# Expert loop of a hybrid attention and MoE layer: one instruction per cast, subtraction and eviction, and four buffers per expert weight with lower parts written over them

## The chip, the core and the metric

The kernel runs on one core of a Trainium2 chip. The metric is the device time of one execution in microseconds (us), as the median of several runs. Its engines are TensorE (PE in the profile, its weight loads PEld), VectorE (DVE), ScalarE (ACT), GpSimd (POOL) and SyncE (SP), which here only issues transfers. Sixteen DMA engines carry the transfers of all queues.

## What is computed

One layer of an encoder over 512 tokens of width 1024: a mixer (gated MLP beside latent attention), then a mixture of experts. The change concerns the second half:

```python
# t: 512 tokens x 1024; 64 experts, each token goes to 8 of them
scores = sigmoid(t @ w_router)
...                                   # group-limited top 8, weights w normalized
for each expert e:
    hg = t @ w_gate[e]                # 1024 x 256
    hu = t @ w_up[e]                  # 1024 x 256
    hw = silu(hg) * hu * combine[:, e]
    routed += hw @ w_down[e]          # 256 x 1024
shared = (silu(t @ ws_gate) * (t @ ws_up)) @ ws_down
x = x + g2 * (routed + shared)
```

All inputs are float32. Each expert's weights are 3 x 1 MB, 3.15 million bytes, and each is read once.

## The kernel before

The kernel is written out engine by engine: each of the five has its own list of instructions, executed in order, and semaphores tie the lists together. There is no scheduler.

**Precision.** A product of two float32 matrices is made of three passes in TensorE's reduced float32 format (fp32r). Each operand is split: the high part is a cast by ACT (`gu_high`, `d_high`, `xeT_high`, `hwT_high`), the low part is what VectorE gets when it subtracts the high part from the whole (`gu_low`, `d_low`, `xeT_low`, `hwT_low`, all through the helper `lowered`, L1503). TensorE then multiplies high by high, high by low and low by high (L574 to L576) into one PSUM bank.

**One expert.** GpSimd gathers the expert's rows (up to 128 tokens) from `h2_rows` in DRAM into `xe` by an indirect DMA, three experts ahead. TensorE transposes them (8 transposes, L810) into two PSUM banks, ACT and VectorE split them. The gate and up weights come as two halves of the 1024 rows (`w_gu0`, `w_gu1`, 1 MB each, gate and up side by side), the down weights as `w_d`. After the 24 matmuls of gate and up, ACT takes the silu, VectorE multiplies (`hw`), TensorE transposes `hw`, both parts are made, and 12 matmuls give the output rows in two banks. VectorE evicts them times a gate vector into `oute`, and GpSimd adds them to `out` in DRAM by an indirect DMA (L530). A scatter isn't issued before the one ahead of it has landed.

**The pipeline.** In step E each engine works on three experts. TensorE: transpose `hw` of E, gate/up of E+1, transpose rows of E+2, down of E. VectorE: `hwT_low` of E, `gu_low` half 0 of E+2, `hw` of E+1, `xeT_low` of E+2, `gu_low` half 1 of E+2, output of E, `d_low` of E+1. ACT casts in the same order. The first four and last four experts are written out, the rest is a loop of four steps.

**Buffers.** `w_gu` and `w_d` have two buffers each; high and low parts have one each. SP reloads a buffer when the subtraction that reads it is done:

```python
wait(sp, gu_low_ok[half], num(E, -1))
load_gate_up(num(E), E[1] % 2, half)
```

**Ahead of the loop.** SP issues in order: weights of the shared expert's gate and up (`ws_g`, `ws_u`), the last quarter of the normalized rows (`h2`) as a store to DRAM, once VectorE has made it (`h2_ok`), then `ws_d`, and then the experts' weights. ACT waits for all four of these stores (`st_h2`) before it writes the router's sigmoid `sco`, because `sco` lies where `h2` lay. From `sco` VectorE makes the selection and the `keys`, TensorE transposes them, VectorE searches in them, and the result `src_tab` tells GpSimd which rows to gather. In between TensorE and the others do the shared expert; its sum with the residual `x_sb` is stored to `out` in four parts (`st_x`) before the first scatter.

Of the kernel before, what the change touches and what calls it, by code (L numbers as in the profile page):

```python
# [22 lines left out]
F32 = mybir.dt.float32  # L23
# [23 lines left out]
def trunk_kernel(nc, a, out):  # L47
# [31 lines left out]
    with ExitStack() as ctx:  # L79
# [11 lines left out]
        bank = [ctx.enter_context(nc.psum_tensor(f"bank{i}", [P, BANK], F32)) for i in range(8)]  # L91
# [80 lines left out]
        w_gu = [[at(f"w_gu{half}_{i}", 40 + 16 * half + 8 * i, [P, 2, HC, FF]) for i in range(2)] for half in range(2)]  # L172
        w_d = [at(f"w_d{i}", 72 + 8 * i, [P, FC, D]) for i in range(2)]
        gu_high = [at(f"gu_high{half}", kb, [P, 2, HC, FF], F32R) for half, kb in enumerate((16, 88))]
        gu_low = [at(f"gu_low{half}", kb, [P, 2, HC, FF], F32R) for half, kb in enumerate((24, 102))]
        d_high = at("d_high", 112, [P, FC, D], F32R)
        d_low = at("d_low", 120, [P, FC, D], F32R)
# [8 lines left out]
        hwT_high = at("hwT_high", 183, [P, FC, P], F32R)  # L186
        hwT_low = at("hwT_low", 184, [P, FC, P], F32R)
# [14 lines left out]
        def small(name, shape, dt=F32):  # L202
# [63 lines left out]
        (consts, dve_step, pool_step, silu_c, rs_ok, col_ok, col_mm, ada_dve, acc_ok, ada_mm, mod_ok, g1_ok,  # L266
         g2_ok, ss_ok, std_ok, h_ok, hT_tr, hT_raw, hT_ok, wsT_tr, wsT_ok, proj_mm, proj_ok) = (sem(n) for n in (
            "consts", "dve_step", "pool_step", "silu_c", "rs_ok", "col_ok", "col_mm", "ada_dve", "acc_ok", "ada_mm",
            "mod_ok", "g1_ok", "g2_ok", "ss_ok", "std_ok", "h_ok", "hT_tr", "hT_raw", "hT_ok", "wsT_tr", "wsT_ok", "proj_mm", "proj_ok"))
        (stats_ok, vstats_ok, vstd_ok, lstd_ok, lrstd_ok, latn_ok, latT_tr, latT_ok, v_ok, gate_mm, gate_ok, kpe_ok, up_mm, up_ok, sq_ok,  # L270
         ssq_ok, qstd_ok, ang_ok, trig_ok, qk_ok, qkT_tr, qkT_ok) = (sem(n) for n in (
            "stats_ok", "vstats_ok", "vstd_ok", "lstd_ok", "lrstd_ok", "latn_ok", "latT_tr", "latT_ok", "v_ok", "gate_mm", "gate_ok", "kpe_ok",
            "up_mm", "up_ok", "sq_ok", "ssq_ok", "qstd_ok", "ang_ok", "trig_ok", "qk_ok", "qkT_tr", "qkT_ok"))
        (s_mm, nmax_ok, exp_ok, pT_tr, pT_ok, av_mm, o_ok, mix_v, oss_ok, ostd_ok, orstd_ok, mix_ok, mixT_tr, out_mm,
         x1_ok, ss2_ok, std2_ok, h2_ok, st_h2, h2T_tr, h2T_ok, rt_mm, sco_ok, selm_ok, pos_mm, lmat_ok, list_mm,
         list_ok) = (sem(n) for n in (
            "s_mm", "nmax_ok", "exp_ok", "pT_tr", "pT_ok", "av_mm", "o_ok", "mix_v", "oss_ok", "ostd_ok", "orstd_ok", "mix_ok",
# [1395 lines left out]
```

## Time and profile before

| | us |
|---|---|
| median of 3 runs | 1078.32 |
| lowest and highest run | 1072.11 and 1082.28 |
| span of the profiled execution, first to last instruction | 1060.5 |
| TensorE busy | 953.4 (90%) |
| VectorE busy | 880.5 (83%) |
| ScalarE busy | 611.8 (58%) |
| GpSimd busy | 273.5 (26%) |

The span is that of a profiled execution and leaves out what lies before its first instruction and after its last one; no separate time is recorded for that execution. It is 17.8 us below the median of the runs. In rows of the profile, L is a line of the kernel, `out<-in` are the tiles written and read, and a bracket at the end of a row tells how long the engine was idle before it and what ended that.

### The profile page before, as it was taken

The page shows a single profiled execution, that of the slowest core. Times are in us where ns is not written, and L with a number is a line of the kernel's source. Part 1 is how long each engine was busy: PE and PEld are TensorE (multiplying, and loading weights), DVE is VectorE, ACT ScalarE, POOL GpSimd, SP SyncE. Part 2 cuts the span into 40 slices and gives each one's busy share as a digit, 9 for nine tenths or more (in the row PEclk, how much of TensorE's full clock was granted, in tenths as well). Part 3 has the DMA queues.
Part 4 walks back from the last instruction along what each step waited for, and adds up shares of the span by engine and source line. Part 5 has one row for each costly group of instructions (what it writes and reads, how often), then busy time and mean ns, then how long its engine had stood idle before and what let it go on. Part 6 is the DMA issues. An engine that isn't in the chain of part 4 may idle for free.

```text
span 1060.5 us, 14279 instructions
## 1 busy us (share of the span) xinstructions
PE 953.4 (90%) x4323; PEld 744.9 (70%) x4324; DVE 880.5 (83%) x1276; ACT 611.8 (58%) x961; POOL 273.5 (26%) x181
## 2 busy tenths in 40 slices
PE   1899999997999889999999999999998999899895
PEld 1654665876887568777778777787776777777773
DVE  4887775354548779999999999999998999999994
ACT  4215443554022157777777777776776777777672
POOL 1000205400000103242433423343333233333231
PEclk9899999588998999999999999999999999999998
DMA  9995222000044488999999999999999999999982
GB/s 351 396 381 206 80 79 109 1 1 1 40 178 184 132 308 286 368 368 340 342 357 344 370 352 342 361 349 359 322 345 353 314 345 365 360 359 352 358 290 48
DMA packets 93682, 286.27 MB, mean 270 GB/s; under 512 B 19497, under 2 KB 20009, under 8 KB 92753
## 3 DMA queue, kind: packets, MB, share of 16 engines
q1 hardware_dynamic: 71424, 248.04, 62.5%
q0 software_dynamic: 19056, 36.89, 13.9%
q10 hardware_dynamic: 3168, 0.94, 0.4%
q8 instruction: 16, 0.26, 0.1%
q14 instruction: 18, 0.14, 0.0%
HBM read 282.50 MB, written 37.88 MB: 302 GB/s over the span
## 4 chain that ended last, share of the span: by engine, by line
DMA 43%; PE 33%; DVE 11%; issue 8%; ACT 3%; POOL 1%; POOLq 0%; SPq 0%; DVEq 0%; ACTq 0%
DMA out<-oute,src_tab 31%; PE bank L613 9%; DMA xe<-h_rows,src_tab 6%; DMA w_gu<-in_w_exp_up 5%; PE bank L574 4%; PE bank L576 4%; PE bank L575 4%; DVE gu_low L1503 4%; PE bank L698 2%; PE bank L777 2%; PE bank L715 2%; DVE oute L1539 2%; POOL out L530 1%; DMA x_sb<-in_x 1%; PE bank L794 1%
## 5 line engine op out<-in xcount | busy, mean ns | idle before, releaser
L1503 DVE TENSOR_TENSOR gu_low<-w_gu,gu_high 128x1024 fp32r<-128x1024 f32 x256 | 301.6, 1221 | 9.7 <-ACT gu_high L1115 5.4
L1115 ACT CAST gu_high<-w_gu 128x1024 fp32r<-128x1024 f32 x256 | 256.7, 1055 | 76.4 <-PE bank L576 49.7
L530 POOL DMA_INDIRECT out<-oute,src_tab x64 | 133.2, 2081 | 426.7 <-DMA out<-oute,src_tab 291.1
L574 PE MATMUL bank<-gu_high,xeT_high 128*128 128x512 f32 x512 | 208.4, 407 | 4.5 <-DVE xeT_low L1503 4.2
L576 PE MATMUL bank<-gu_high,xeT_low 128*128 128x512 f32 x512 | 202.1, 395 | 0.0
L575 PE MATMUL bank<-gu_low,xeT_high 128*128 128x512 f32 x512 | 201.8, 394 | 0.0
L1503 DVE TENSOR_TENSOR d_low<-w_d,d_high 128x1024 fp32r<-128x1024 f32 x128 | 150.6, 1220 | 0.0
L1121 ACT CAST d_high<-w_d 128x1024 fp32r<-128x1024 f32 x128 | 128.3, 1056 | 12.9 <-PE bank L576 12.0
L574 PEld LDWEIGHTS bank<-gu_high,xeT_high 128*128 128x128 f32 x512 | 97.0, 189 | 26.3 <-issue 3.9
L574 PE MATMUL bank<-d_high,hwT_high 128*128 128x512 f32 x256 | 109.2, 427 | 6.7 <-DVE hwT_low L1503 6.5
L524 POOL DMA_INDIRECT xe<-h_rows,src_tab x64 | 100.6, 1571 | 53.2 <-DVE src_tab L1575 27.8
L576 PEld LDWEIGHTS bank<-gu_high,xeT_low 128*128 128x128 f32 x512 | 96.6, 189 | 22.4
L575 PEld LDWEIGHTS bank<-gu_low,xeT_high 128*128 128x128 f32 x512 | 96.9, 189 | 19.8 <-issue 0.2
L810 PE MATMUL bank<-ident,xe 128*128 128x128 f32 x512 | 70.8, 281 | 40.5 <-DMA xe<-h_rows,src_tab 38.4
L810 PEld LDWEIGHTS bank<-ident,xe 128*128 128x128 f32 x512 | 63.5, 192 | 58.7 <-issue 54.3
L576 PE MATMUL bank<-d_high,hwT_low 128*128 128x512 f32 x256 | 104.0, 406 | 0.0
L575 PE MATMUL bank<-d_low,hwT_high 128*128 128x512 f32 x256 | 102.9, 402 | 0.0
L1503 DVE TENSOR_TENSOR xeT_low<-bank,xeT_high 128x512 fp32r<-128x512 f32 x128 | 82.3, 685 | 21.4 <-ACT xeT_high L1131 20.2
L1131 ACT CAST xeT_high<-bank 128x512 fp32r<-128x512 f32 x128 | 68.8, 590 | 52.1 <-PE bank L810 50.0
L1539 DVE TENSOR_TENSOR oute<-bank,mod_rows 128x512 f32<-128x512 f32 x128 | 82.2, 685 | 8.6 <-PE bank L576 8.6
L574 PEld LDWEIGHTS bank<-d_high,hwT_high 128*128 128x128 f32 x256 | 50.3, 196 | 16.0 <-DVE d_low L1503 4.6
L576 PEld LDWEIGHTS bank<-d_high,hwT_low 128*128 128x128 f32 x256 | 49.7, 194 | 11.6
(283 smaller groups left out, 1277.1 us busy)
## 6 DMA issues: line engine op xcount, KB each, us to landing
w_gu<-in_w_exp_gate SPq DMA_DIRECT2D x128, 512.0 KB
w_gu<-in_w_exp_up SPq DMA_DIRECT2D x128, 512.0 KB
w_d<-in_w_exp_down SPq DMA_DIRECT2D x128, 512.0 KB
ada_w<-in_w_ada SPq DMA_DIRECT2D x8, 2048.0 KB
first_w<-in_w_ada SPq DMA_DIRECT2D x3, 2048.0 KB, 22.9
w_out_sb<-in_w_out SPq DMA_DIRECT2D x2, 2048.0 KB, 7.3
w_lat_sb<-in_w_in SPq DMA_DIRECT2D x1, 2688.0 KB, 23.2
x_sb<-in_x SPq DMA_DIRECT2D x1, 2048.0 KB, 13.7
```

Of the source, the lines that this page charges most:

```text
L524: pool.indirect_dma_start(xe[i][:], None, h2_dram, bass.IndirectOffsetOnAxis(ap=rows, axis=0), bounds_check=last_row, oob_is_err=False).th ...
L530: pool.indirect_dma_start(out_rows, bass.IndirectOffsetOnAxis(ap=rows, axis=0), oute[i][:], None, bounds_check=last_row, oob_is_err=False, ...
L574: pe.matmul(dst, xh, wh, start=start, stop=False)
L575: pe.matmul(dst, xh, wl, start=False, stop=False)
L576: return pe.matmul(dst, xl, wh, start=False, stop=stop)
L613: last = pe.matmul(bank[2 + i % 4][:, 0:n1 - n0], hT[:, c, t * P:(t + 1) * P], w[:, c, n0:n1], start=(c == 0), stop=(c == C - 1))
L810: last = pe.transpose(bank[c // 4][:, c % 4 * P:(c % 4 + 1) * P], xe[b][:, c:D:C], ident[:])
L1115: act.copy(gu_high[half][:, m], w_gu[half][i][:, m]).then_inc(gu_high_ok[half], 1)
L1121: act.copy(d_high[:, m], w_d[i][:, m]).then_inc(d_high_ok, 1)
L1131: act.copy(xeT_high[i][:, m * HC:(m + 1) * HC, :], bank[m][:].rearrange("p (c n) -> p c n", c=HC)).then_inc(xe_high_ok, 1)
L1503: return dve.tensor_tensor(low, whole, high.bitcast(F32), ALU.subtract)
L1539: last = dve.tensor_tensor(oute[i][:, cols], bank[4 + m][:], mod[:, GATE2, cols], ALU.mult)
```

## The change

It does four things.

1. Where ACT or VectorE worked through a tile in two halves, one instruction now does all of it: the casts `gu_high` and `d_high` (128x2048 in place of two 128x1024), `xeT_high` and the subtraction `xeT_low` (128x1024 in place of two 128x512, over two PSUM banks that are now one tensor, `twin`), the subtractions `gu_low` and `d_low`, and the output's eviction.
2. The low part is written over the loaded weights: `gu_low` and `d_low` name the same memory as `w_gu` and `w_d`. What the old low tiles held, and memory of tiles that are done by then (the residual's `x_sb`, the shared weights' `ws_d`), gives four buffers per weight in place of two.
3. SP may reload a buffer when the matmuls that read its low part are done, and it does so for four experts ahead. So the first three experts load at once, as far as their memory is free: expert 2's down weights wait for the shared expert's last gate/up matmuls (`sgu_mm`), expert 3's gate/up for the stored residual (`st_x`).
4. The store of the last quarter of `h2` and the load of `ws_d` now stand in SP's step of expert 2. Several semaphores for square roots and reciprocals are merged into `std_ok` and `rstd_ok`, with the counts that belong to each event.

```diff
+        GU_AT = ((40, 48, 24, 0), (56, 64, 102, 8))
+        D_AT = (72, 80, 120, 175.5)
...
-            sp.wait_ge(h2_ok, T)
-            sp.dma_start(h2_dram[(T - 1) * P:T * P, 0:D], h2[:, T - 1]).then_inc(st_h2, 16)
-            sp.dma_start(ws_d[:], a["w_sh_down"][0].rearrange("(p c) n -> p c n", c=FC)).then_inc(ld["wsd"], 16)
...
             def down_step(E):
-                wait(sp, d_low_ok, num(E, -1))
+                wait(sp, d_mm, num(E, -3))
                 apart(sp, "sp")
-                load_down(num(E), E[1] % 2)
+                load_down(num(E), E[1] % 4)
 
             def step(E):
+                if unrolled(E, 2):
+                    sp.wait_ge(h2_ok, T)
+                    sp.dma_start(h2_dram[(T - 1) * P:T * P, 0:D], h2[:, T - 1]).then_inc(st_h2, 16)
+                    sp.dma_start(ws_d[:], a["w_sh_down"][0].rearrange("(p c) n -> p c n", c=FC)).then_inc(ld["wsd"], 16)
+                if unrolled(E, 3):
+                    sp.wait_ge(sgu_mm, T)
+                    down_step((None, 2))
+                    sp.wait_ge(st_x, 16 * T)
+                    sp.wait_ge(sd_mm, T)
                 for half in range(2):
-                    wait(sp, gu_low_ok[half], num(E, -1))
+                    wait(sp, (gu_mm0, gu_mm)[half], num(E, -3))
                     apart(sp, "sp")
-                    load_gate_up(num(E), E[1] % 2, half)
-                if not (E[0] is None and E[1] == 0):
+                    load_gate_up(num(E), E[1] % 4, half)
+                if not (unrolled(E, 0) or unrolled(E, 3)):
                     down_step(after(E, -1))
...
             def gate_up_low(half, i, n):
-                wait(dve, (gu_mm0, gu_mm)[half], n)
-                for m in range(2):
-                    dve.wait_ge(gu_high_ok[half], times(n, 2) + (m + 1))
-                    last = lowered(gu_low[half][:, m], w_gu[half][i][:, m], gu_high[half][:, m])
-                last.then_inc(gu_low_ok[half], 1)
+                dve.wait_ge(gu_high_ok[half], n + 1)
+                lowered(gu_low[half][i][:], w_gu[half][i][:], gu_high[half][:]).then_inc(gu_low_ok[half], 1)
...
             def rows_high(i, n):
                 act.wait_ge(xeT_tr, n + 1)
-                for m in range(2):
-                    act.copy(xeT_high[i][:, m * HC:(m + 1) * HC, :], bank[m][:].rearrange("p (c n) -> p c n", c=HC)).then_inc(xe_high_ok, 1)
+                act.copy(xeT_high[i][:], twin[0][:].rearrange("p (c n) -> p c n", c=C)).then_inc(xe_high_ok, 1)
...
-                for m in range(2):
-                    cols = slice(m * BANK, (m + 1) * BANK)
-                    last = dve.tensor_tensor(oute[i][:, cols], bank[4 + m][:], mod[:, GATE2, cols], ALU.mult)
-                last.then_inc(oute_ok, 1)
+                dve.tensor_tensor(oute[i][:], twin[2][:], mod[:, GATE2], ALU.mult).then_inc(oute_ok, 1)
```

On SP's queue ahead of the expert loop, just behind the loads of `ws_g` and `ws_u`, this stood before (`h_rows` is the store of normalized rows; in a name like `w_gu_0_138` the digit tells the buffer):

```order
L428 DMA h_rows<-h_sb 128x1024 [waits h2_ok]
L429 DMA ws_d<-in_w_sh_down 128x2048
L435 DMA w_gu_0_138<-in_w_exp_gate 128x1024
L435 DMA w_gu_0_138<-in_w_exp_up 128x1024
L435 DMA w_gu_0_140<-in_w_exp_gate 128x1024
L435 DMA w_gu_0_140<-in_w_exp_up 128x1024
L435 DMA w_gu_1_139<-in_w_exp_gate 128x1024
L435 DMA w_gu_1_139<-in_w_exp_up 128x1024
L435 DMA w_gu_1_141<-in_w_exp_gate 128x1024
L435 DMA w_gu_1_141<-in_w_exp_up 128x1024
L440 DMA w_d_142<-in_w_exp_down 128x1024 x2
L435 DMA w_gu_0_138<-in_w_exp_gate 128x1024 [waits gu_low0_ok]
```

And now:

```order
L437 DMA w_gu_0_138<-in_w_exp_gate 128x1024
L437 DMA w_gu_0_138<-in_w_exp_up 128x1024
L437 DMA w_gu_0_142<-in_w_exp_gate 128x1024
L437 DMA w_gu_0_142<-in_w_exp_up 128x1024
L437 DMA w_gu_1_139<-in_w_exp_gate 128x1024
L437 DMA w_gu_1_139<-in_w_exp_up 128x1024
L437 DMA w_gu_1_143<-in_w_exp_gate 128x1024
L437 DMA w_gu_1_143<-in_w_exp_up 128x1024
L442 DMA w_d_146<-in_w_exp_down 128x1024 x2
L452 DMA h_rows<-h_sb 128x1024 [waits h2_ok]
L453 DMA ws_d<-in_w_sh_down 128x2048
L437 DMA w_gu_2_140<-in_w_exp_gate 128x1024
```

The store and `ws_d` moved behind the weights of experts 0 and 1, and expert 2's weights follow them without a wait.

One step of the expert loop on VectorE, before:

```order
L1503 TENSOR_TENSOR hwT_low<-bank,hwT_high 128x256 [waits hwT_high_ok,d_mm]
L1503 TENSOR_TENSOR gu_low_146<-w_gu_0_138,gu_high_144 128x1024 [waits gu_high0_ok,gu_mm0]
L1503 TENSOR_TENSOR gu_low_146<-w_gu_0_138,gu_high_144 128x1024 [waits gu_high0_ok]
L1527 SCALAR_TENSOR_TENSOR hw_159<-bank,slots_222,sgate_157 128x256 [waits hwT_tr,silu_ok]
L1503 TENSOR_TENSOR xeT_low_176<-bank,xeT_high_175 128x512 [waits xe_high_ok,gu_mm]
L1503 TENSOR_TENSOR xeT_low_176<-bank,xeT_high_175 128x512 [waits xe_high_ok]
L1503 TENSOR_TENSOR gu_low_147<-w_gu_0_140,gu_high_145 128x1024 [waits gu_high1_ok,gu_mm]
L1503 TENSOR_TENSOR gu_low_147<-w_gu_0_140,gu_high_145 128x1024 [waits gu_high1_ok]
L1539 TENSOR_TENSOR oute_150<-bank,mod_rows 128x512 [waits st_y,d_mm]
L1539 TENSOR_TENSOR oute_150<-bank,mod_rows 128x512
L1503 TENSOR_TENSOR d_low<-w_d_143,d_high 128x1024 [waits d_high_ok,d_mm]
L1503 TENSOR_TENSOR d_low<-w_d_143,d_high 128x1024 [waits d_high_ok]
```

The same step now:

```order
L1511 TENSOR_TENSOR hwT_low<-bank,hwT_high 128x256 [waits hwT_high_ok,d_mm]
L1511 TENSOR_TENSOR gu_low_2_152<-w_gu_2_140,gu_high_162 128x2048 [waits gu_high0_ok]
L1528 SCALAR_TENSOR_TENSOR hw_174<-bank,slots_237,sgate_172 128x256 [waits hwT_tr,silu_ok]
L1511 TENSOR_TENSOR xeT_low_191<-bank,xeT_high_190 128x1024 [waits xe_high_ok,gu_mm]
L1511 TENSOR_TENSOR gu_low_2_156<-w_gu_2_144,gu_high_163 128x2048 [waits gu_high1_ok]
L1538 TENSOR_TENSOR oute_165<-bank,mod_rows 128x1024 [waits st_y,d_mm]
L1511 TENSOR_TENSOR d_low_159<-w_d_147,d_high 128x2048 [waits d_high_ok]
```

Twelve instructions became seven, in the same order; each subtraction now waits for the whole cast.

## Rows read from the trace of the kernel before

**Rows 1.** The page: the span, and share of 16 DMA engines by queue.

```profile
span 1060.5 us, 14279 instructions
...
q1 hardware_dynamic: 71424, 248.04, 62.5%
q0 software_dynamic: 19056, 36.89, 13.9%
```

**Rows 2.** Order of time on GpSimd: first and last scatter.

```profile
399.29 1.79 POOL L530 DMA_INDIRECT out<-oute,src_tab  x1 [17.68 <-DVE oute L1539]
...
1054.64 1.55 POOL L530 DMA_INDIRECT out<-oute,src_tab  x1 [6.87 <-DVE oute L1539]
```

**Rows 3.** Windows (us): busy time and instructions by engine, clock, DMA share, GB/s.

```profile
330.00:360.00 30.00, 27.10 (x111) 19.16 (x110) 23.03 (x61) 1.40 (x4) 2.10 (x2) 0.89 0.08 23
360.00:410.00 50.00, 41.76 (x179) 31.64 (x179) 41.27 (x65) 25.19 (x40) 8.13 (x8) 0.97 0.83 286
410.00:1020.00 610.00, 567.95 (x2678) 462.53 (x2676) 584.50 (x700) 445.26 (x641) 216.97 (x117) 0.99 1.00 351
```

**Rows 4.** Order of time on VectorE: half 0 of two experts that follow each other.

```profile
850.10 2.35 DVE L1503 TENSOR_TENSOR gu_low<-w_gu,gu_high 128x1024 fp32r<-128x1024 f32 x2
...
860.03 2.35 DVE L1503 TENSOR_TENSOR gu_low<-w_gu,gu_high 128x1024 fp32r<-128x1024 f32 x2
```

**Rows 5.** Waits, 500 to 1000 us: total us, times, longest.

```profile
POOL out L530 <- DMA out<-oute,src_tab: 223.0, 34, 8.3
...
PE bank L810 <- DMA xe<-h_rows,src_tab: 31.2, 24, 3.2
...
ACT gu_high L1115 <- DMA w_gu<-in_w_exp_up: 16.5, 7, 3.0
DVE xeT_low L1503 <- ACT xeT_high L1131: 13.3, 17, 2.8
```

**Rows 6.** Groups by form, 500 to 1000 us (busy, mean ns); below, order of time.

```profile
L1503 DVE TENSOR_TENSOR gu_low<-w_gu,gu_high 128x1024 fp32r<-128x1024 f32 x192 | 226.3, 1221 | 4.4 <-ACT gu_high L1115 1.3
L1503 DVE TENSOR_TENSOR xeT_low<-bank,xeT_high 128x512 fp32r<-128x512 f32 x94 | 60.4, 685 | 14.4 <-ACT xeT_high L1131 13.3 <-issue 1.2
...
702.42 0.61 SPq L435 DMA_DIRECT2D w_gu<-in_w_exp_up  x1
703.48 0.49 PE L574 MATMUL bank<-gu_high,xeT_high 128*128 128x512 f32 x1
...
709.20 1.13 PE L810 MATMUL bank<-ident,xe 128*128 128x128 f32 x8
...
710.37 1.08 ACT L1131 CAST xeT_high<-bank 128x512 fp32r<-128x512 f32 x2 [0.68 <-PE bank L810]
711.33 2.01 ACT L1115 CAST gu_high<-w_gu 128x1024 fp32r<-128x1024 f32 x2
...
716.50 2.01 ACT L1115 CAST gu_high<-w_gu 128x1024 fp32r<-128x1024 f32 x2 [1.01 <-PE bank L576]
```

**Rows 7.** Order of time ahead of the loop, on SP's queue and ACT.

```profile
311.04 0.33 SPq L428 DMA_DIRECT2D h_rows<-h_sb  x1
...
315.07 1.28 ACT L1096 ACT_TABLE_LOAD   x1 [1.63 <-DMA h_rows<-h_sb]
316.37 0.38 ACT L1096 ACTIVATE sco<-bank 128x256 f32<-128x256 f32 x1
...
325.10 1.99 ACT L1115 CAST gu_high<-w_gu 128x1024 fp32r<-128x1024 f32 x2 [0.50 <-DMA w_gu<-in_w_exp_up]
...
360.44 0.33 SPq L435 DMA_DIRECT2D w_gu<-in_w_exp_gate  x1
```

**Rows 8.** Order of time: keys, their transposes, and the gather after the stored residual.

```profile
325.32 0.43 DVE L1466 TENSOR_TENSOR keys<-selm,backward 128x256 f32<-128x256 f32 x1
...
330.00 0.38 PE L853 MATMUL bank<-ident,keys 128*128 128x128 f32 x2
...
380.56 1.04 POOL L524 DMA_INDIRECT xe<-h_rows,src_tab  x1 [3.16 <-DMA out<-x_sb]
```

More of the change, by code:

```diff
@@ L89, in sem @@
             return ctx.enter_context(nc.semaphore(name))
-        bank = [ctx.enter_context(nc.psum_tensor(f"bank{i}", [P, BANK], F32)) for i in range(8)]
+        twin = [ctx.enter_context(nc.psum_tensor(f"bank{i}", [P, 2 * BANK], F32)) for i in range(4)]
+        bank = [twin[i // 2][:, i % 2 * BANK:(i % 2 + 1) * BANK] for i in range(8)]
         x = at("x_sb", 0, [P, T, D])
@@ L283, in trunk_kernel @@
             "sgu_mm", "ssilu_ok", "shw_ok", "shT_tr", "shT_ok", "sd_mm", "sh_ok"))
-        ld_gu = [[sem(f"ld_gu{half}_{i}") for i in range(2)] for half in range(2)]
-        ld_d = [sem("ld_d0"), sem("ld_d1")]
+        ld_gu = [[sem(f"ld_gu{half}_{i}") for i in range(4)] for half in range(2)]
+        ld_d = [sem(f"ld_d{i}") for i in range(4)]
         ld_xe = [sem(f"ld_xe{i}") for i in range(4)]
@@ L299, in num @@
             return r + d if m is None else m * 4 + (r + d)
-        def pairs(E, d=0):
-            m, r = E
-            return r // 2 + 1 + d if m is None else m * 2 + (r // 2 + 1 + d)
         def fours(E):
@@ L319, in first, with unrolled @@
             return E[0] is None and E[1] == 0
+        def unrolled(E, r):
+            return E[0] is None and E[1] == r
         def wait(eng, s, value):
@@ L374, in trunk_kernel @@
         NI = T * H
-        EXTRA0 = NE // 2
+        EXTRA0 = NE // 4
         HW = HC // 2
@@ L828, in hidden_T, with down @@
                 last.then_inc(hwT_tr, 1)
-            def down(n):
+            def down(slot, n):
                 pe.wait_ge(d_low_ok, n + 1)
@@ L897, in step @@
                     rows_T_of(after(E, 2))
-                down(num(E))
+                down(E[1] % 4, num(E))
             every_expert(pe, step)
@@ L1143, in gate_up_high_of @@
             def gate_up_high_of(half, E):
-                gate_up_high(half, E[1] % 2, times(pairs(E), 32), num(E))
+                gate_up_high(half, E[1] % 4, times(fours(E), 32), num(E))
             def down_high_of(E):
-                down_high(E[1] % 2, times(pairs(E), 16 * FC), num(E))
+                down_high(E[1] % 4, times(fours(E), 16 * FC), num(E))
             def rows_high_of(E):
@@ L1536, in out_copy @@
                 wait(dve, st_y, stores)
-                for m in range(2):
-                    cols = slice(m * BANK, (m + 1) * BANK)
-                    last = dve.tensor_tensor(oute[i][:, cols], bank[4 + m][:], mod[:, GATE2, cols], ALU.mult)
-                last.then_inc(oute_ok, 1)
+                dve.tensor_tensor(oute[i][:], twin[2][:], mod[:, GATE2], ALU.mult).then_inc(oute_ok, 1)
             def gate_up_low_of(half, E):
-                gate_up_low(half, E[1] % 2, num(E))
+                gate_up_low(half, E[1] % 4, num(E))
             def rows_low_of(E):
```

109 lines of the change are left out of this document (53 added, 56 removed).

## Prediction, made before the changed kernel had run

> **What bounds the kernel now.** I read the page's spans and queues first, then a table of windows, then the waits and the order of time on the engines that wait. The span is 1060.5 us [rows 1]. Nearly two thirds of it is the expert loop: the first expert's rows are scattered at 399.29 us and the last one's at 1054.64 us [rows 2], so one expert takes (1054.64 - 399.29) / 63 = 10.40 us. Three resources could set that pace.
>
> VectorE looks like the bound: its busy time is 584.5 of 610 us between 410 and 1020 us, 96% [rows 3]. In stretches where nothing disturbs it, the first subtraction of one expert starts at 850.10 and that of the next at 860.03 us [rows 4]: 9.93 us, all of it filled. But 9.93 is not 10.40. In the same 610 us the 16 DMA engines have a busy share of 1.00 at 351 GB/s [rows 3]. I check this against the work per expert. The weight queue (q1) took 62.5% of 1060.5 us for 248.04 MB, which is 2.67 us per MB. An expert's weights are 6 transfers of 512 KB, 3.15 MB, so 8.4 us. The gather and scatter queue (q0) took 13.9%, 147 us, over 64 experts: 2.3 us each. Together 10.7 us per expert [rows 1], against a pace of 10.40. The transfers alone fill the loop. VectorE follows a little behind, and TensorE (568 of 610 us) behind that.
>
> The waits say the same. GpSimd waits 223.0 us in 500 us for the scatter before to land, ACT's cast waits 16.5 us for weights, TensorE 31.2 us for gathered rows [rows 5]. VectorE itself waits 13.3 us, for the cast of rows that came late.
>
> The stretch before the loop matters as much. From 330 to 360 us the DMA engines are idle (share 0.08), from 360 to 410 us they are at 0.83 [rows 3]: that is free time for weights, but the chain of routing steps that leads to the first expert runs through it.
>
> **The change, part by part.**
>
> *One instruction for a pair, on VectorE.* A 128x1024 subtraction takes 1221 ns, a 128x512 one 685 ns [rows 6]: 1.047 ns per column and 149 ns fixed, so one of 2048 columns takes 2.29 us. The pair takes 2.35 us from start to end [rows 4], because the second starts before the first has ended. So a merged pair saves 0.06 us, not 0.15. With five pairs per expert (two gate/up halves, down, rows, output) that is 0.3 us, at most 19 us in 64 experts if VectorE were the bound. The Trainium skill, in "VectorE: DVE Perf Modes", section on the TRN2 errata, says that a large tile pays the fixed cost once and many small ones pay it each, with (N+151) cycles at 0.96 GHz for a float32 tensor_tensor; by that rule alone the sum would be 5 x 0.157 x 64 = 50 us (an estimate from that page). The pair's row speaks against that size.
>
> *The same on ACT.* The pair of casts takes 2.00 us [rows 6]; merged, hardly less. The cost: the subtraction could start when the first half was cast, 1.05 us in, and now waits for the whole. In an undisturbed step this closes a ring over two experts: from the end of the rows' transposes (709.20 + 1.13 = 710.33 us) to the end of the cast of half 1 (711.33 + 2.01 = 713.34), 3.0 us; from there VectorE's whole step to its next rows' subtraction, 9.93 - 0.3 = 9.6; then TensorE from the start of gate/up (703.48) to the end of the transposes, 6.85 [rows 6]. That is 19.5, so 9.75 us per expert, not 9.6. The merged instructions thus could give 0.2 us per expert. Under a DMA pace of 10.40 they give nothing; the cover is the 0.5 us per expert by which DMA is later than VectorE.
>
> *Four buffers per weight in the loop.* Before, the load for an expert two ahead is issued when a subtraction has read the buffer: 702.42 us, needed by the cast at 716.50 us, 14 us later [rows 6]. Now a buffer is freed by the matmul that reads the overwritten half, but four experts ahead: some 30 us of lead. This removes late landings (16.5 us of ACT's waits), but moves no byte less, and a full set of DMA engines can't be filled further. So the pace stays: 0 us, between -2 and +5 (scatters queue behind more weights; they already do so in every cycle).
>
> *Shared counters.* Square roots and reciprocals now count on one semaphore each, and every wait asks for the same event as before: 0.
>
> *The order on SP's queue ahead of the loop.* This is the part with a price. Before, the last store of the normalized rows (h_rows, 0.5 MB) goes out at 311.04 us, behind ws_g and ws_u only, and has landed at 315.07, where ACT's table load waits for it; the router's sigmoid starts at 316.37 [rows 7]. Now experts 0 and 1 (8 transfers of gate/up) and the down weights of expert 0 (2) stand ahead of that store: 10 x 0.524 = 5.24 MB. They wait for nothing. Rates: from 315.07 to 325.10 us, where the second half of gate/up lands, 1.05 + 2.10 = 3.15 MB came, 314 GB/s [rows 7]: 16.7 us for 5.24 MB. Full engines at 2.67 us per MB [rows 1] give 14.0. I take 14.5, nearer to the second, since nothing else is queued there. The sigmoid has no slack: the table load takes the 1.3 us up to it. Behind it VectorE's keys start at 325.32 us and TensorE transposes them only at 330.00 us, when its shared matmuls are done [rows 8]; 330.00 - 325.75 = 4.25 us of slack. So TensorE, and with it the chain of searches, indices, gathers and shared expert, is 14.5 - 4.25 = **10.2 us** late (9.7 to 12.4). Behind this store there also wait ws_d (needed some 20 us later, no cost) and GpSimd's gathers (later still).
>
> In the Trainium skill, "DMA: Bandwidth & Descriptors", section "Queues, rings and completion order", each DMA engine consumes a queue's descriptors in ring order, but later ones may complete earlier. The rows agree with the first half: the store took 4.0 us behind two shared weights, though it is the smallest. If the store could overtake, the sum would lose this whole term.
>
> *Prologue.* In the first two experts VectorE waits for casts, so the lost halves cost: +1 us (0 to 3). Together the first scatter comes **11 us** later.
>
> *Prefetch in the idle time.* Expert 2's gate/up and expert 1's down (3.15 MB, 8.4 us of all engines) now load before 345 us and not from 360.44 us on [rows 7]. But expert 3's buffer is the residual's, x_sb, so its load waits until the residual is stored: 380.56 us before [rows 8], now 392. DMA work done from 330 to 410 us: before 0.08 x 30 + 0.83 x 50 = 43.9 us [rows 3]. Now: 1 us of tail, 8.4 prefetched, 2.8 for expert 2's down, 5.6 for the residual (2.1 MB at 2.67), 2 for three gathers, and 18 from 392 on: 38 us. DMA is **6 us** behind.
>
> **The sum.** Two clocks run: DMA, 6 us behind and full to the end, and the chain of first expert to last, 11 us behind at the same pace. If DMA alone decided, the span would be 1066.5; if the start decided, 1071.5. At first three experts are on hand, so compute can catch up part; I take +8. The merged instructions and the lead give nothing on top. Against its own span: 1060.5 + 8 = 1068.5. The three runs have their median at 1078.32, 17.8 above this span; I put the same on top: 1086.3, rounded to **1086**.
>
> **The rivals.**
>
> *The loop gets faster.* If DMA's share of 1.00 were only queueing, waits and jitter would make up the 0.47 us between 9.93 and 10.40, and four buffers with merged instructions would bring 9.75: 63 x 0.65 = 41 us less, and 11 later at the start: 1048. For it: VectorE at 96%, late weights, and steps of 9.93 us that do occur. Against it: 10.7 us of transfer work per expert. Chance 0.20.
>
> *No delay at the front.* If the store isn't held up, or the routing chain has slack that I don't see, prefetch counts alone: 8.4 us of DMA work moved into idle time, 1078.3 - 8 = 1070. Against it: the sigmoid starts at the very end of the table load behind that store. Chance 0.08.
>
> *Slower.* Scatter and gather share the engines with the weights, and the next scatter isn't issued before the last has landed [rows 5]. If a deeper queue of weights lengthens each landing by 0.5 us, the scatters' chain sets 10.9 us per expert: 63 x 0.5 = 31 us, with the start 1078.3 + 11 + 31 = 1120. It decides from the point where weights outstanding are more than now at every scatter; against it, the share is 1.00 already. Chance 0.14, most of it with half that size.
>
> **How the numbers follow.** The forecast case (0.58) spans 1080 to 1094: 6 less a few by DMA alone, 12.5 + 3 at the start. To leave out no more than 2 in 10 the range must reach into the faster rival in part (the loop gains only some of it) and into the slower one: 1057 to 1104. A measurement of this kernel can tell some 1%, 10.8 us. Slower by more (over 1089.1): 0.20 from the forecast case, whose centre is close, and 0.13 of the slower rival, 0.33. Faster by more (under 1067.5): 0.19 of the faster rival and 0.02 of the second, 0.21. Within: 0.46.
>
> **What would show it.** The store's landing near 329 us and the sigmoid near 331; keys transposed near 340; first scatter near 410; DMA share 1.00 again from about 392 us, pace 10.3 to 10.5 per expert; subtractions of 2.29 and casts near 1.97 us; VectorE's share lower, at 92 to 94%, with its idle time before rows and gate/up half 1. A pace under 10.1 with DMA share under 0.97 would prove the main step wrong; a sigmoid at 316 the front one.

## The result, and the profile after

In 20 runs each the changed kernel has a median of 1079.01 us (1066.58 to 1098.32), the kernel before 1065.93 us (1060.27 to 1087.93). The ratio is 1.0117, 95% interval 1.008 to 1.0153, so the change costs about 12.5 us. The profiled run of the changed kernel took 1079.09 us, 1.9 us more than its span. In some executions of any kernel here the chip grants a lower clock, for some per cent more time; ratios leave these out, but the profiles of `store_behind`, `pairs_kept`, `merge_act`, `gu_pairs`, `less_before` and `pairs_store_first` are of that kind, with late first scatters, and only their loops are read. One profile doesn't tell small differences in pace: `store_behind`, whose loop is that of the kernel before, has (1090.32 - 425.75) / 63 = 10.55 us per expert beside 10.40.

The page of the changed kernel (span, queues), its windows (busy us and instructions of PE, PEld, DVE, ACT, POOL, then clock, DMA share, GB/s), and the scatters in order of time:

```profile
span 1077.2 us, 13333 instructions
...
q1 hardware_dynamic: 71424, 248.04, 61.2%
q0 software_dynamic: 19056, 36.89, 14.0%
```

```profile
330.00:360.00 30.00, 22.91 (x80) 16.69 (x81) 24.34 (x78) 3.53 (x7) 2.05 (x4) 0.72 0.14 53
360.00:410.00 50.00, 40.45 (x162) 29.86 (x161) 36.58 (x51) 16.58 (x20) 7.94 (x9) 0.93 0.69 246
410.00:1020.00 610.00, 569.65 (x2653) 461.12 (x2652) 560.27 (x404) 428.64 (x404) 235.69 (x116) 0.98 0.99 348
```

```profile
387.71 1.52 POOL L535 DMA_INDIRECT xe<-h_rows,src_tab  x1 [3.16 <-DMA out<-x_sb]
408.92 3.71 POOL L541 DMA_INDIRECT out<-oute,src_tab  x1 [19.70 <-DVE oute L1538]
...
1071.47 1.55 POOL L541 DMA_INDIRECT out<-oute,src_tab  x1 [6.24 <-DVE oute L1538]
```

Two things stand against [rows 2, 3]. The first scatter comes at 408.92 in place of 399.29 us. And the pace is (1071.47 - 408.92) / 63 = 10.52 us per expert in place of 10.40. Together +16.8 us of span. VectorE does 24 us less work in the same 610 us, and the kernel is still no faster in the loop.

The front, in order of time on SP's queue, ACT, VectorE and TensorE:

```profile
301.65 0.33 SPq L431 DMA_DIRECT2D ws_g<-in_w_sh_gate  x1
...
308.61 1.05 SPq L452 DMA_DIRECT2D h_rows<-h_sb  x1
...
325.31 1.28 ACT L1107 ACT_TABLE_LOAD   x1 [15.36 <-DMA h_rows<-h_sb]
326.60 0.39 ACT L1107 ACTIVATE sco<-bank 128x256 f32<-128x256 f32 x1
...
335.55 0.42 DVE L1474 TENSOR_TENSOR keys<-selm,backward 128x256 f32<-128x256 f32 x1
336.03 0.69 PE L864 MATMUL bank<-ident,keys 128*128 128x128 f32 x2 [9.36 <-DVE keys L1474]
```

The store is issued at 308.61 us and lands at 325.31, 16.7 us later, where it took 4.0 [rows 7]. Before, the keys were ready 4.25 us before TensorE came to them [rows 8]; now TensorE waits 9.36 us for them.

The waits from 500 to 1000 us (total us, times, longest) and the groups by form:

```profile
POOL out L541 <- DMA out<-oute,src_tab: 191.6, 31, 7.5
PEld bank L821 <- DMA xe<-h_rows,src_tab: 45.0, 36, 3.5
PE bank L821 <- DMA xe<-h_rows,src_tab: 29.5, 25, 3.1
DVE xeT_low L1511 <- ACT xeT_high L1139: 20.8, 22, 3.2
DVE gu_low L1511 <- ACT gu_high L1125: 17.6, 38, 0.5
```

```profile
L1511 DVE TENSOR_TENSOR gu_low<-w_gu,gu_high 128x2048 fp32r<-128x2048 f32 x96 | 219.4, 2286 | 17.9 <-ACT gu_high L1125 17.6
L541 POOL DMA_INDIRECT out<-oute,src_tab x47 | 117.8, 2506 | 289.4 <-DMA out<-oute,src_tab 191.6 <-DVE oute L1538 90.0 <-issue 7.8
```

Against [rows 5]: ACT's 16.5 us for late weights are gone, as four buffers should do. New are 17.6 us of VectorE ahead of `gu_low`, in 38 short waits for the cast (0.03 us per expert before, 0.37 now), and its wait for rows has grown from 13.3 to 20.8 us.

### The profile page after: what moved, and what is told of

It is laid out like the page before. It is cut to its first block, busy times and chain, and to the rows that moved or that the text cites. A ratio compares the mean times of both kernels' runs of the same rounds, so it can differ in the third digit from the quotient of the medians.

```text
span 1077.2 us, 13333 instructions
## 1 busy us (share of the span) xinstructions
PE 962.4 (89%) x4323; PEld 750.3 (70%) x4324; DVE 861.2 (80%) x956; ACT 598.2 (56%) x705; POOL 300.6 (28%) x181
## 4 chain that ended last, share of the span: by engine, by line
DMA 39%; PE 34%; issue 9%; DVE 7%; ACT 5%; POOL 4%; SPq 1%; POOLq 0%; DVEq 0%; ACTq 0%
DMA out<-oute,src_tab 24%; DMA xe<-h_rows,src_tab 13%; PE bank L624 9%; PE bank L585 4%; PE bank L586 4%; PE bank L587 4%; POOL out L541 4%; ACT gu_high L1125 3%; PE bank L709 2%; PE bank L821 2%; DVE oute L1538 2%; PE bank L726 2%; DMA h_rows<-h_sb 2%; PE bank L805 1%; DMA x_sb<-in_x 1%
## 5 line engine op out<-in xcount | busy, mean ns | idle before, releaser
L1511 DVE TENSOR_TENSOR gu_low<-w_gu,gu_high 128x2048 fp32r<-128x2048 f32 x128 | 292.6, 2286 | 27.7 <-ACT gu_high L1125 27.3
L1125 ACT CAST gu_high<-w_gu 128x2048 fp32r<-128x2048 f32 x128 | 244.8, 1913 | 65.9 <-PE bank L587 65.9
L541 POOL DMA_INDIRECT out<-oute,src_tab x64 | 160.4, 2507 | 409.3 <-DMA out<-oute,src_tab 249.1
L1511 DVE TENSOR_TENSOR d_low<-w_d,d_high 128x2048 fp32r<-128x2048 f32 x64 | 146.0, 2282 | 2.0 <-ACT d_high L1130 2.0
L1130 ACT CAST d_high<-w_d 128x2048 fp32r<-128x2048 f32 x64 | 122.5, 1914 | 17.3 <-PE bank L587 17.1
L585 PE MATMUL bank<-d_high,hwT_high 128*128 128x512 f32 x256 | 111.4, 435 | 7.9 <-DVE hwT_low L1511 7.9
L821 PE MATMUL bank<-ident,xe 128*128 128x128 f32 x512 | 74.6, 290 | 39.9 <-DMA xe<-h_rows,src_tab 39.4
L1511 DVE TENSOR_TENSOR xeT_low<-bank,xeT_high 128x1024 fp32r<-128x1024 f32 x64 | 78.1, 1220 | 27.7 <-ACT xeT_high L1139 27.0
L1139 ACT CAST xeT_high<-bank 128x1024 fp32r<-128x1024 f32 x64 | 65.0, 1016 | 55.0 <-PE bank L821 55.0
L1538 DVE TENSOR_TENSOR oute<-bank,mod_rows 128x1024 f32<-128x1024 f32 x64 | 77.9, 1217 | 10.6 <-PE bank L587 10.6
L585 PEld LDWEIGHTS bank<-d_high,hwT_high 128*128 128x128 f32 x256 | 51.4, 201 | 17.6 <-DVE d_low L1511 5.1
```

What stands on the lines that cost most here:

```text
L541: pool.indirect_dma_start(out_rows, bass.IndirectOffsetOnAxis(ap=rows, axis=0), oute[i][:], None, bounds_check=last_row, oob_is_err=False, ...
L585: pe.matmul(dst, xh, wh, start=start, stop=False)
L821: last = pe.transpose(bank[c // 4][:, c % 4 * P:(c % 4 + 1) * P], xe[b][:, c:D:C], ident[:])
L1125: act.copy(gu_high[half][:], w_gu[half][i][:]).then_inc(gu_high_ok[half], 1)
L1130: act.copy(d_high[:], w_d[i][:]).then_inc(d_high_ok, 1)
L1139: act.copy(xeT_high[i][:], twin[0][:].rearrange("p (c n) -> p c n", c=C)).then_inc(xe_high_ok, 1)
```

## The experiments

Each ratio is against the kernel before on the same chip. "Before" is the kernel before, "after" the changed one.

### The store's place, both ways

`store_first` is the changed kernel with the store and `ws_d` issued ahead of the experts' weights; `store_behind` is the kernel before with the same lines moved the other way, behind experts 0 and 1. The edit of `store_first`:

```diff
+            sp.wait_ge(h2_ok, T)
+            sp.dma_start(h2_dram[(T - 1) * P:T * P, 0:D], h2[:, T - 1]).then_inc(st_h2, 16)
+            sp.dma_start(ws_d[:], a["w_sh_down"][0].rearrange("(p c) n -> p c n", c=FC)).then_inc(ld["wsd"], 16)
...
-                if unrolled(E, 2):
-                    sp.wait_ge(h2_ok, T)
-                    sp.dma_start(h2_dram[(T - 1) * P:T * P, 0:D], h2[:, T - 1]).then_inc(st_h2, 16)
-                    sp.dma_start(ws_d[:], a["w_sh_down"][0].rearrange("(p c) n -> p c n", c=FC)).then_inc(ld["wsd"], 16)
```

> The changed kernel, with the store of the last quarter of the normalized rows and the load of ws_d put back ahead of all expert weights on SP's queue; merged instructions, four buffers and the early loads of experts 1 and 2 stay. Theory (the store's place costs the 12 us; in the loop DMA sets the pace): the sigmoid comes some 14 us earlier against ws_g than in the changed kernel, the keys' transposes 9.5 us earlier, and the ratio to the kernel before is 0.993 to 1.001, since 8.4 us of weights now load in idle time. Rival (the loss is in the loop: merged instructions give up the overlap of halves and hold up the scatters, 10.52 against 10.40 us per expert): the store's place is worth little, ratio 1.005 to 1.011.

> The kernel before, with one thing changed: the same store and the load of ws_d stand behind the weights of experts 0 and 1. Theory: the sigmoid is 14 us later, the keys' transposes 9 to 10 us, and the time goes up by about that, ratio 1.007 to 1.012. Rival (the loop is the place of the loss): ratio 0.999 to 1.003.

`store_first`: ratio 1.0055 (1.0005 to 1.0105). `store_behind`: 1.0159 (1.0068 to 1.0251). Neither came out as the theory had it: `store_first` lies in the range of the rival, and `store_behind` above both, though its interval covers the theory's range. (The medians of all runs of `store_first` and of the kernel before are 1064.88 and 1065.96 us, so the 0.5% is at the edge of what can be told.) In order of time, `store_first`:

```profile
305.18 0.33 SPq L433 DMA_DIRECT2D h_rows<-h_sb  x1
...
310.48 0.38 ACT L1106 ACTIVATE sco<-bank 128x256 f32<-128x256 f32 x1
...
395.93 3.71 POOL L540 DMA_INDIRECT out<-oute,src_tab  x1 [19.69 <-DVE oute L1537]
```

The sigmoid is back to 5.3 us behind the store's issue (5.3 in [rows 7] too) and the first scatter comes 13.0 us earlier than in the changed kernel. From the store's issue to the first scatter it takes 90.75 us here and 399.29 - 311.04 = 88.25 before: 2.5 us more, which is what merging costs in the prologue (`merged_only` below, with the order on the queue unchanged: 2.7). So the traces bear out the theory for the front and the rival for the loop, where `store_first` still has (1059.00 - 395.93) / 63 = 10.52 us per expert. By the ratios the store's place is worth 7 to 17 us in these two pairs, and 20 in the pair with halves below; by the trace, 13.

### Merged or in halves, two or four buffers

`merged_only` puts all merged casts, subtractions and evictions into the kernel before; `pairs_kept` undoes them in the changed kernel. The core of the edit:

```diff
-                for m in range(2):
-                    dve.wait_ge(gu_high_ok[half], times(n, 2) + (m + 1))
-                    last = lowered(gu_low[half][:, m], w_gu[half][i][:, m], gu_high[half][:, m])
-                last.then_inc(gu_low_ok[half], 1)
+                dve.wait_ge(gu_high_ok[half], n + 1)
+                lowered(gu_low[half][:], w_gu[half][i][:], gu_high[half][:]).then_inc(gu_low_ok[half], 1)
```

> The kernel before, with the merged instructions alone; two buffers, separate low tiles and the old order on SP's queue. Theory: pace by DMA, no gain and a cost in the first two experts only, ratio 0.999 to 1.003. Rival: 0.12 us per expert, 7 us, plus the first experts, ratio 1.006 to 1.010.

> The changed kernel, with all casts, subtractions and evictions in pairs of halves as before; four buffers, lower parts written over the weights and the new order on SP's queue stay. Theory: DMA sets the pace of the loop, so the pairs change little: 1 to 3 us less than the changed kernel, from the first two experts; ratio to before 1.007 to 1.012. Rival (merged instructions cost 0.12 us per expert): 7 us less than the changed kernel, ratio 1.003 to 1.006, and the scatter's issue on GpSimd back from 2.5 to 2.1 us.

`merged_only`: ratio 1.0362 (1.0257 to 1.0468), pace 10.79. `pairs_kept`: 0.999 (0.9928 to 1.0053), pace 10.18. Both are outside both expectations: merging costs about three times the rival's 0.12 us per expert. (By the spans of the two profiles `merged_only` is 26.9 us longer than the kernel before, 2.5%; the ratio may be somewhat high.) So with two buffers merging costs 0.39 us per expert, with four 0.34; and four buffers gain 0.22 to 0.27. Both terms stood at zero in the prediction. First and last scatter and the window of `merged_only`, then of `pairs_kept`:

```profile
401.98 1.65 POOL L531 DMA_INDIRECT out<-oute,src_tab  x1 [19.79 <-DVE oute L1530]
...
1081.55 1.55 POOL L531 DMA_INDIRECT out<-oute,src_tab  x1 [6.32 <-DVE oute L1530]
```

```profile
410.00:1020.00 610.00, 559.03 (x2598) 452.44 (x2596) 550.36 (x395) 420.69 (x395) 217.72 (x112) 0.98 0.99 340
```

```profile
420.25 1.78 POOL L541 DMA_INDIRECT out<-oute,src_tab  x1 [17.62 <-DVE oute L1548]
...
1061.59 1.55 POOL L541 DMA_INDIRECT out<-oute,src_tab  x1 [6.86 <-DVE oute L1548]
```

```profile
410.00:1020.00 610.00, 576.92 (x2740) 469.57 (x2739) 592.77 (x716) 453.79 (x657) 230.28 (x118) 0.99 1.01 359
```

With a share of 0.99 the engines move 340 GB/s, with 1.01 359. So a share of one did not mean that no more would pass.

### Which half of the merging costs

`merge_act` merges only ACT's casts (VectorE's halves both wait for the whole cast), `merge_dve` only VectorE's work (it waits for both halves of the cast). `gu_pairs` merges all but gate and up. The line of `merge_act`, then two of `merge_dve`:

```diff
+                act.copy(gu_high[half][:], w_gu[half][i][:]).then_inc(gu_high_ok[half], 1)
...
+                dve.wait_ge(gu_high_ok[half], times(n, 2) + 2)
+                lowered(gu_low[half][:], w_gu[half][i][:], gu_high[half][:]).then_inc(gu_low_ok[half], 1)
```

> The kernel before (two buffers, the store in its old place), in which only ACT's casts of gu, d and rows are merged; VectorE still subtracts in halves, and both halves wait for the whole cast. All casts and subtractions merged, this kernel's pace was 10.79 us per expert in place of 10.40, +24 us. Theory A, lost overlap of cast and subtraction: the cost comes with the merged casts, since the first half can't be subtracted while the second is cast: pace 10.7 to 10.8, +18 to +25 us, ratio 1.017 to 1.024 (if clocks and transfers go as before). Theory B, long VectorE instructions keep GpSimd from writing the scatters' and gathers' descriptors: VectorE's instructions are as short as before, so pace 10.4 to 10.5, ratio 1.00 to 1.005, the scatter's issue 2.1 us as before.

> The kernel before, in which only VectorE's subtractions and evictions are merged; ACT casts in halves. A subtraction needs both casts, so it waits for the whole pair here too, and TensorE gets the rows' low part in one piece. Theory A: the same lost overlap as with merged casts, so the two kernels with half of the merging cost the same, each +18 to +25 us (the costs don't add). Theory B: only this one is slow, pace 10.7 to 10.8, with a scatter issue of 2.4 us in place of 2.1.

> The kernel before with the casts and subtractions of d and rows and the output's eviction merged, but gate and up in halves as before. With everything merged VectorE idled 1.01 us per expert between 500 and 1000 us (before 0.42), of that 0.48 ahead of gu_low for its cast (before 0.03) and 0.54 ahead of xeT_low for rows (before 0.28). If the lost overlap of cast and subtraction of gate and up is the cost, it goes: pace 10.3 to 10.4, ratio 0.995 to 1.003. If long VectorE instructions as such are the cost, d_low, rows and output still are long: pace 10.55 to 10.65, ratio 1.010 to 1.016.

`merge_act`: 1.0074 (1.0027 to 1.0122). `merge_dve`: 1.0387 (1.0321 to 1.0453), pace 11.05. `gu_pairs`: 1.0018 (0.9964 to 1.0072). Neither theory came out whole. With gate and up in halves the cost is gone by the ratio, although the other VectorE instructions are long: for A. The pace in the profile of `gu_pairs`, (1081.34 - 415.48) / 63 = 10.57, lies where the other theory had it; but `store_behind`, with all in halves, has 10.55. But A wanted the first two alike, and they are 3% apart: the merged casts alone cost 8 us, the merged subtractions 41. The waits of `merge_dve`, 500 to 1000 us, and its scatters' group:

```profile
DVE xeT_low L1504 <- ACT xeT_high L1132: 36.3, 25, 4.1
ACT slots L1127 <- DMA xe<-h_rows,src_tab: 33.3, 25, 3.1
DVE gu_low L1504 <- ACT gu_high L1116: 24.1, 40, 0.7
```

```profile
L531 POOL DMA_INDIRECT out<-oute,src_tab x45 | 112.5, 2501 | 306.1 <-DMA out<-oute,src_tab 214.6 <-DVE oute L1533 84.0 <-issue 7.5
```

Per expert VectorE idles 0.54 us for the overlap and 0.81 for late rows, 1.37 in all; before it was 0.42. The rows are the larger part, and nothing in the edit touches the gather.

### The transfers relieved

`less_before` and `less_merged` cut the down weights' load in the kernel before and in `merged_only` (`part` holds in three of four steps of the loop, where the product then uses stale columns, which leaves the times readable but the output wrong):

```diff
-                    sp.dma_start(w_d[i][:, j], src[:, j]).then_inc(ld_d[i], 16)
+                    n1 = 64 if part else D
+                    sp.dma_start(w_d[i][:, j, 0:n1], src[:, j, 0:n1]).then_inc(ld_d[i], 16)
```

> The kernel before, in which three of four steps of the loop load 64 of the 1024 columns of each half of an expert's down weights; the rest of the tile is what an earlier expert left. That is 0.74 MB less per expert on average, 2.0 us of all DMA engines by 2.67 us per MB. The prediction's reading (the transfers set the pace of 10.40): pace falls to VectorE's 9.93, 61 x 0.47 = 28 us less, ratio 0.974. If waits and jitter of the engines set it: pace stays above 10.2, ratio 0.99 to 1.

> The same cut of the down weights' load in the kernel before with all casts, subtractions and evictions merged (full load: 10.79 us per expert). If the cost of merging comes about only beside full transfers, pace falls below the relieved kernel before, to 9.6 to 9.75, ratio 0.96. If it is the lost overlap of cast and subtraction by itself (theory A), pace stays 0.3 to 0.4 above the relieved kernel before, near 10.3, ratio 0.99 to 1.0.

`less_before`: 0.9869 (0.9818 to 0.9919), DMA share 0.91. `less_merged` has no interval, only two runs that can be compared, 1046.07 and 1050.25 us, beside 1044.45 to 1049.46 of `less_before`; as far as these tell, merging then costs nothing (the paces are 10.17 and 10.24), a result between the two expectations. The gain in `less_before` is half of what the DMA theory asked for. VectorE leaves little room for more: it is busy for 487.92 of the 500 us from 500 to 1000, at 10.24 per expert 10.0 us of work, so it is the next bound, and not at 9.93. So the transfers bounded the loop only loosely.

### The gather one expert earlier

The waits pointed to the rows. In `merged_only`, the waits from 500 to 1000 us, then in order of time:

```profile
POOL out L531 <- DMA out<-oute,src_tab: 243.1, 37, 7.6
POOL out L531 <- DVE oute L1530: 57.0, 9, 8.2
...
DVE xeT_low L1501 <- ACT xeT_high L1129: 25.0, 23, 4.5
```

```profile
712.69 1.22 DVE L1530 TENSOR_TENSOR oute<-bank,mod_rows 128x1024 f32<-128x1024 f32 x1
...
714.76 2.80 POOL L531 DMA_INDIRECT out<-oute,src_tab  x1 [6.39 <-DVE oute L1530]
...
715.97 1.04 PE L811 MATMUL bank<-ident,xe 128*128 128x128 f32 x8
...
716.36 2.28 DVE L1501 TENSOR_TENSOR gu_low<-w_gu,gu_high 128x2048 fp32r<-128x2048 f32 x1
...
717.87 1.68 POOL L525 DMA_INDIRECT xe<-h_rows,src_tab  x1 [0.31 <-issue]
...
722.28 1.22 DVE L1530 TENSOR_TENSOR oute<-bank,mod_rows 128x1024 f32<-128x1024 f32 x1
...
725.95 2.28 DVE L1501 TENSOR_TENSOR gu_low<-w_gu,gu_high 128x2048 fp32r<-128x2048 f32 x1
...
726.87 1.16 PE L811 MATMUL bank<-ident,xe 128*128 128x128 f32 x8 [0.90 <-DMA xe<-h_rows,src_tab]
```

Two undisturbed subtractions are 9.59 us apart: merging does shorten VectorE's step, from 9.93 [rows 4]. But this ring goes around: output done at 713.91, scatter issued, then the gather at 717.87, its rows there at 726.87 (9.0 us later), transposed, cast, subtracted, and the output of that step done 7.5 us behind the transposes' start (723.50 - 715.97, a step earlier). 12.96 + 7.53 = 20.5 us over two experts, 10.25 each. That is longer than either VectorE step. The gather is issued "three experts ahead", yet only one step before its rows are needed.

In most steps another wait ends later than this ring's. A scatter waits for the output and for the landing of the scatter ahead of it, and the gather stands behind it. Over the whole loop of `merged_only` the landing came last ahead of 49 scatters, which went out 10.89 us after the one before on average, and the output ahead of 12 (10.24 us). In the kernel before it was 44 (10.69 us) and 17 (9.53 us). So a gather is held up by the output or, more often, by the landing. `merged_early` issues each gather for one expert further on; the four row buffers allow it:

```diff
-                g = e + 3
+                g = e + 4
...
-                        pool.wait_ge(xeT_tr, e)
-                        pool.wait_ge(w_ok, e)
+                    pool.wait_ge(xeT_tr, e + 1)
+                    pool.wait_ge(w_ok, e + 1)
```

> The kernel before with everything merged, and one thing more: GpSimd issues each gather one place earlier, ahead of the scatter of its step and so ahead of the wait for the scatter before it, in the same four row buffers. If late rows carry a part of the merging's cost, VectorE's wait ahead of xeT_low falls from 0.54 to about 0.1 us per expert and the pace from 10.79 to 10.35 to 10.5, ratio 1.01 in place of 1.036. If the gather is late because the engines are full and not because of its place, or the lost overlap alone counts, pace stays at 10.7 to 10.8, ratio 1.03 or more.

`merged_early`: 0.9877 (0.982 to 0.9934), from 1.0362 without it; pace 10.37. The pace came out as expected, the ratio better than expected, and more than the spans of the two profiles show (1087.4 to 1058.2 us, 2.7%, beside 4.9 points). Its waits, 500 to 1000 us, and window:

```profile
ACT gu_high L1115 <- DMA w_gu<-in_w_exp_up: 91.0, 52, 3.9
DVE gu_low L1501 <- ACT gu_high L1115: 35.7, 36, 2.7
DVE xeT_low L1501 <- ACT xeT_high L1129: 0.2, 1, 0.2
```

```profile
410.00:1020.00 610.00, 575.15 (x2692) 465.78 (x2691) 566.02 (x409) 427.83 (x411) 237.37 (x117) 0.99 1.00 352
```

VectorE's wait for rows fell from 25.0 to 0.2 us. Now ACT waits 91.0 us for weights: with the late rows gone, two buffers and the transfers are what is late. This shows that the gather's place behind the scatter carries the cost. It doesn't tell which of the scatter's two waits does, since the gather now stands ahead of both; and no run let a scatter go out before the one ahead had landed. Even in the fastest kernel below 41 of 63 scatters went out on that landing, 10.08 us apart, at a pace of 10.09, so whether the scatters' own chain sets the pace there is an open rival.

### The parts that gain, together

`pairs_store_first` is `pairs_kept` with the store in its old place, and `pairs_first_early` has the earlier gather as well.

> The changed kernel with the two parts undone that cost: halves in place of merged instructions, and the store and ws_d in their old place. What stays is four buffers per weight. From the single parts: pace 10.18 to 10.25 in place of 10.40, first scatter near 397 us, so 10 to 14 us under the kernel before, ratio 0.987 to 0.991. If the gain of four buffers came from the late start alone (more weights on hand when the loop begins), the ratio is 0.996 to 1.002.

> The kernel with four buffers, halves and the store first, and with gathers one place earlier. VectorE's idle time with four buffers and halves was 0.24 us per expert, near all of it ahead of the rows' subtraction. If the gather's place makes that wait, pace 10.0 to 10.1 and ratio 0.978 to 0.983; if not, as without it.

`pairs_store_first`: 0.9802 (0.9735 to 0.9869), better than expected, with the expected pace (10.25). `pairs_first_early`: 0.9723 (0.9669 to 0.9776), 1039.45 us median beside 1067.24, faster than both kernels; its pace is 10.09, as expected. The two intervals overlap, so the step between them, 0.8 points, isn't clear of noise. The window of `pairs_first_early`:

```profile
410.00:1020.00 610.00, 584.76 (x2756) 478.36 (x2754) 594.98 (x720) 453.05 (x656) 254.76 (x117) 1.00 0.99 347
```

VectorE is busy for 98% of it, and its waits for rows are gone from the list of waits. A merged version with both was not run.

## Why the prediction was right or wrong

The range (1057 to 1104) held the result, 1079.0 against 1086; the forecast case's own band, 1080 to 1094, missed it by 1 us. The span was to grow by 8 us and grew by 16.7. Several terms missed, and partly cancelled, so that the total lay in the range was luck in part: a cost of merging and a gain of four buffers, both put at nothing, stand against each other, and the addend of 17.8 us was wrong and made the forecast 12 us too long.

**The front: right.** Store 14.5 us later behind 5.24 MB: 13.7 by the trace, counted from the issue of `ws_g` (3.5 us earlier here). Keys' transposes 10.2: 9.5. First scatter 11: 13.1, of which the prologue took 2.5 in place of 1. DMA work from 330 to 410 us 38: 0.14 x 30 + 0.69 x 50 = 38.7. The experiments with the store's place confirm the cause in both directions. The store took 16.7 us from issue to landing, behind ten transfers that had been issued ahead of it. The Trainium skill's "DMA: Bandwidth & Descriptors", section "Queues, rings and completion order", has descriptors consumed in ring order; by that rule, the trace agrees.

**"Under a DMA pace of 10.40 they give nothing": this step failed.** It took the DMA share of 1.00 for a bound and the 0.5 us between VectorE's and the DMA's pace for cover. The sum of 10.7 us of transfer work per expert was no lower bound: it is above the 10.40 of the kernel that it was read from, and `pairs_first_early` moves the same bytes per expert in 10.09; a share of 0.98 carried 332 GB/s in `merge_dve` and one of 1.01 carried 359 in `pairs_kept`. What bound in its place was the late gather, behind the output (a ring of 10.25 us in the rows of `merged_only`) or behind the landing of the scatter before; the prediction did not write this ring down; its own ring started at the transposes and left out where the rows come from. Its rows showed it: TensorE's 31.2 us for rows were the largest wait of a computing engine for a transfer [rows 5].

What merging costs when rows are late, worked out from rows: in halves the output of a step is done one rows' cast and half a weights' cast behind the transposes, then 2.35 + 1.28: 1.08 + 1.05 + 3.63 = 5.8 us. Merged, 1.02 + 1.91 + 2.28 + 1.22 = 6.4. In `merge_dve`, 1.08 + 2.01 + 2.28 + 1.22 = 6.6. That is 0.3 to 0.4 us per expert around a ring of two. To it comes the scatter's issue ahead of the gather, 2.13 us mean before, 2.36 in `merged_only` and 2.50 in `merge_dve`, up to 0.2 us per expert. Sum 0.45 and 0.6; by the paces it was 0.39 and 0.65. `merge_act` should have cost 0.4 by this and cost 0.1 by its ratio (its profile's pace of 10.67 is 0.12 above `store_behind`'s), so the account isn't complete. That the gather's place carries the cost is shown by `merged_early`, and the part of the overlap by `gu_pairs`; the split into these terms is only argued, and the share of the scatter's issue too, since no run changed it alone.

**Five pairs save 0.3 us on VectorE: right, and no gain.** Undisturbed steps are 9.59 in place of 9.93, and a pair of 2.35 us became one of 2.28, 0.07 less. The Trainium skill, "VectorE: DVE Perf Modes", section on the TRN2 errata, would give 0.157 us for each pair by the fixed cost (an estimate from that page); the rows don't bear that size out.

**"So the pace stays: 0 us" for four buffers: this term was mis-sized.** It gained 0.22 us per expert, 14 us by the paces; by ratio 2 to 3%. "Moves no byte less" is true of the whole kernel, not of the loop: between first and last scatter 220.9 MB were moved before, 217.3 to 218.7 with four buffers (655.4 us x 337 GB/s; 662.6 x 328; 641.3 x 341). 2.2 to 3.6 MB at 337 GB/s are 6 to 11 us, which had moved ahead of the first scatter (which is also later in both). The prediction had DMA 6 us behind there. The rest may be the late weights (16.5 us of ACT's waits in 500) that it counted as worth nothing.

**The sum.** Taking the ratios apart: merging +27 us (1.0055 against 0.9802), four buffers -21, the store's place +7. These are steps of one chain, so they add up to the measured +13 by construction; they come from different chips, and other steps give other sizes (from `merged_only` merging is +39, and the four buffers after it -33). By the traces' paces and starts the same three are +21, -14 and +10 to 13, in sum +17 to +20 beside 16.7 of span.

**17.8 us on top of the span: wrong.** A run of the changed kernel takes 1.7 to 1.9 us more than its span. The median of three runs was high for this kernel (1078.32; of twenty, 1065.93), and the profiled execution an ordinary one. Against 1065.93 the prediction's +8 reads 1074.

**The rivals.** The faster loop was half right: waits that can be removed made 0.31 of the 0.47 us between 9.93 and 10.40, as `pairs_first_early` shows with 10.09; but merged instructions were no part of it. The slower rival had the right chain, scatter and gather on GpSimd, and the wrong cause: four buffers did not lengthen the scatters' landings (median 9.8 us in `merged_only` with two, 9.4 in the changed kernel, 9.2 in `pairs_kept`). "No delay at the front" is refuted by the 16.7 us that the store took.

## What to carry to other kernels

Merge two instructions into one only where nobody waits for the first of them: here 0.07 us of fixed cost was bought with a whole cast's wait on a path that had little slack. Before taking a busy share of one for a bound, follow the longest round of waits, from an indirect gather's issue to the work that releases the next one, and count in which step it is really issued; moving it one expert ahead, in buffers that were there, took back the whole cost of merging, while with halves and four buffers its 0.8 points are not clear of noise. A small store that a serial chain waits for belongs ahead of bulk prefetches on the same queue.

## What the runs showed of the hardware

A busy share of 0.98 to 1.01 of the DMA engines went with anything from 332 to 359 GB/s of the same traffic.

The issue of one scatter of 128 rows on GpSimd is not a fixed cost. The tile `oute` in `merged_only`, 500 to 1000 us (ns min/median/max, and us from issue to landing):

```profile
L531 POOL DMA_INDIRECT out<-oute,src_tab x47: 1582/2332/3642, 503.8 to 998.7; - x47
...
DMA to landing us min/median/max: 7.8/9.8/11.6
```

It took 1.58 us at best and 3.64 at worst. What sets it can be read off VectorE:

```profile
704.79 0.42 DVE L1501 TENSOR_TENSOR hwT_low<-bank,hwT_high 128x256 fp32r<-128x256 f32 x1
...
705.12 1.58 POOL L531 DMA_INDIRECT out<-oute,src_tab  x1 [7.02 <-DMA out<-oute,src_tab]
705.13 2.32 DVE L1501 TENSOR_TENSOR gu_low<-w_gu,gu_high 128x2048 fp32r<-128x2048 f32 x1
...
713.82 2.28 DVE L1501 TENSOR_TENSOR d_low<-w_d,d_high 128x2048 fp32r<-128x2048 f32 x1
```

The scatter at 714.76 above fell into a subtraction of `d_low` that ended at 716.10, 1.34 us later, and took 2.80 = 1.34 + 1.46 us. The one at 705.12 began when VectorE was at `hwT_low`, whose one input is in PSUM, and took 1.58. From 440 to 1040 us in `merged_only` 49 scatters began inside a subtraction of weights, whose inputs are both in SBUF, and 48 of them took what was left of it and 1.45 to 1.48 us more; the other 6 took 1.58. In `merged_early` one at 799.55 us fell into an `xeT_low`, with an input in PSUM and 1.03 us left, and took 1.58 too. So the issue waits for the end of a running subtraction of weights. The Trainium skill, "SBUF — State Buffer", section "Who interferes with whom", says that a VectorE instruction with two SBUF inputs contends with a GpSimd instruction that reads SBUF; the trace agrees. The mean then depends on when the scatters begin, and not only on the length of VectorE's instructions: in `less_before`, with VectorE in halves, it was 2.55, above `merged_only`'s 2.36, with more scatters going out just behind the output, where `d_low` begins.
